# A decoder layer whose TensorE runs each part of the mixing in two steps, with row sums between them

### What does this kernel compute?

```python
h = x @ w_in
q_a, k_a, v_a, q_r, k_r, v_r, g_r, gate_a, gate_b = jnp.split(h, offsets, axis=-1)
attn = sliding_window_attention(q_a, k_a, v_a, sinks)          # window 128, ALiBi, sink logits
ret = head_group_norm(retention_chunkwise(q_r, k_r, v_r), gain) * silu(g_r)
merged = sigmoid(gate_a) * (attn @ w_attn_branch) + sigmoid(gate_b) * (ret @ w_ret_branch)
x = layer_norm(ALPHA * x + merged @ w_out)
# product keys: per head the 16 best sums of two half scores choose 16 experts
q = (x @ w_query).reshape(T, 8, 2, 128)
half_vals, half_idx = top_k(einsum("thpd,pnd->thpn", q, sub_keys), 16)
experts, gates = top16_of_all_sums(half_vals, half_idx)        # gates: softmax
act = gelu(einsum("phkd,pd->phk", expert_down[experts], x))
y = einsum("phk,phkd->pd", gates * act, expert_up[experts])
x = layer_norm(ALPHA * x + y)
```

### Which lines change?

Efforts, parts and their order stay. For TensorE, a part of the kinds in `STEPS` is cut in two (after the first of its two weight halves, source sides or banks), and a `yield` between them lets `up` run there. The list `TENSOR_EFFORT` gives both steps their own point in the count. TensorE also asks for the parts due at g + 1 in round g, where it asked for those due at g, and the rule that ran the first three parts early (`ahead`, `AHEAD`) is gone. ScalarE and VectorE keep their rounds.

```diff
 MIX_START = 9
-AHEAD = 3
 MIX_END = GROUPS - 7
...
+STEPS = {kind: 2 for kind in ("kv", "qa", "qr", "kr", "vr", "gr", "gate", "out", "query", "branch", "ret_out", "ret_scores")}
+TENSOR_EFFORT = [end - (end - begin) * (n - 1 - i) / n for part, begin, end in zip(PARTS, [0, *EFFORT], EFFORT)
+                 for n in [STEPS.get(part[0], 1)] for i in range(n)]
...
-        def spread(g, mix, done, ahead=False):
+        def spread(g, mix, done, efforts=EFFORT):
             share = EFFORT[-1] * (g - MIX_START + 1) / (MIX_END - MIX_START)
-            goal = sum(effort <= share for effort in EFFORT)
-            if ahead:
-                goal = max(goal, min(AHEAD, (g - MIX_START) // 2 + AHEAD + 1))
+            goal = sum(effort <= share for effort in efforts)
             while done[0] < goal:
                 next(mix)
                 done[0] += 1
...
                                     last = pe.matmul(bank[:, u * NT:u * NT + NT], w[:, u, k, :], xT[:, k, :],
                                                      start=k == 0, stop=k == KD - 1)
+                            if u == 0:
+                                yield
                         last.then_inc(bank_full, 1)
...
# ret_scores and ret_out: between their first and their second bank
                         last.then_inc(bank_full, 1)
+                        yield
                         pe.wait_ge(emptied[bank_no(*part, 1)], free(b, *part, 1))
...
# branch
                                 last = pe.matmul(bank[:, side * NT:side * NT + NT], w[:, m % 2, side * 4 + k, :],
                                                  src[:, k, :], start=k == 0, stop=k == 3)
+                            if side == 0:
+                                yield
...
# out
                                     last = pe.matmul(o, merged[:, k, t * P:t * P + P], w[:, u, k, :],
                                                      start=k == 0, stop=k == KD - 1)
+                            if u == 0:
+                                yield
...
                 for g in range(HEAD, GROUPS):
                     if mix:
-                        spread(g, mix, done, ahead=True)
+                        spread(g + 1, mix, done, TENSOR_EFFORT)
                     up(b, g - 1)
```

### What does the profiler show before the change?

One profiled execution on the slowest core, in us unless ns is written; L12 is line 12 of the kernel. 1 busy time (PEld: TensorE's weight loads), 2 busy tenths in 40 slices (PEclk: granted clock), 3 DMA queues, 4 the chain that ended last, 5 costly groups with the idle time before them and its releaser, 6 DMA issues.

```text
span 3297.9 us, 36582 instructions
## 1 busy us (share of the span) xinstructions
PE 2285.6 (69%) x10624; PEld 1240.8 (38%) x10624; DVE 2183.1 (66%) x5201; ACT 807.7 (24%) x2952; POOL 1163.0 (35%) x1028
## 2 busy tenths in 40 slices
PE   8988458787677557788777566877867555555554
PEld 7877224554444223554534133544534201001000
DVE  2226787765568887756477878765567987756444
ACT  2001133222222224222222223322222222222222
POOL 0000333333344333434334433433333444445542
PEclk9999778999888778899978787999988877776777
DMA  4342899999999998999999998999999999999997
GB/s 167 115 153 87 346 375 383 420 421 421 400 418 409 409 382 345 421 421 421 418 395 421 407 412 348 407 421 421 419 396 421 382 421 421 413 420 406 422 421 320
DMA packets 170565, 1238.93 MB, mean 376 GB/s; under 512 B 18928, under 2 KB 19056, under 8 KB 20208
## 3 DMA queue, kind: packets, MB, share of 16 engines
q0 software_dynamic: 147456, 1073.81, 79.1%
q1 hardware_dynamic: 21744, 158.44, 12.1%
q10 hardware_dynamic: 1152, 4.19, 0.3%
HBM read 1232.17 MB, written 4.19 MB: 375 GB/s over the span
## 4 chain that ended last, share of the span: by engine, by line
DMA 39%; PE 24%; DVE 19%; issue 12%; ACT 4%; POOL 2%; DVEq 0%; POOLq 0%; ACTq 0%; SPq 0%
DMA rows<-rows_dram,expert 38%; PE ps L666 10%; PE ps L525 8%; DVE rows L1046 5%; POOL rows L344 2%; PE ps L520 2%; PE ps L630 2%; DVE rest L711 1%; PE ps L617 1%; DMA weights<-weights_dram 1%; DVE laid L991 1%; ACT diag L454 1%; DVE onehot L918 1%; DVE onehot L923 1%; DVE part_e L925 1%
## 5 line engine op out<-in xcount | busy, mean ns | idle before, releaser
L344 POOL DMA_INDIRECT rows<-rows_dram,expert x1024 | 1162.8, 1136 | 2099.5 <-PE ps L666 1476.2
L1046 DVE CUSTOM_DVE_ANT_0 rows<-rows,laid 128x1024 f32<-128x1024 f32 x1024 | 1227.0, 1224 | 730.5 <-DMA rows<-rows_dram,expert 702.0
L666 PE MATMUL ps<-rows,diag 128*32 128x512 f32 x4096 | 1088.2, 748 | 815.4 <-ACT diag L454 815.0
L666 PEld LDWEIGHTS ps<-rows,diag 128*32 128x32 f32 x4096 | 205.0, 125 | 1556.0 <-ACT diag L454 1121.4
L525 PE MATMUL ps<-xT,weights 128*128 128x256 f32 x2880 | 665.5, 391 | 32.0 <-DMA weights<-weights_dram 11.4
L525 PEld LDWEIGHTS ps<-xT,weights 128*128 128x128 f32 x2880 | 556.5, 196 | 187.7 <-issue 88.5
L444 ACT ACTIVATE hact<-hdot 128x2 f32<-128x2 f32 x512 | 103.9, 203 | 1882.5 <-DVE hdot L1046 1882.0
L454 ACT ACTIVATE diag<-const,hact 128x32 f32<-128x32 f32 x1024 | 272.8, 313 | 59.2 <-PE ps L666 43.0
L447 ACT ACTIVATE hact<-hact,gate 128x1 f32<-128x1 f32 x1024 | 245.6, 286 | 16.8
L630 PE MATMUL ps<-weights,merged 128*128 128x128 f32 x1024 | 125.2, 287 | 18.3 <-DVE merged L854 18.3
L520 PEld LDWEIGHTS ps<-weights,xT 128*128 128x128 f32 x1152 | 130.8, 192 | 14.6 <-issue 14.3
(11 more groups left out here) (140 smaller groups left out, 1392.8 us busy)
## 6 DMA issues: line engine op xcount, KB each, us to landing
weights<-weights_dram SPq DMA_DIRECT2D x140, 1024.0 KB, 9.0
rows<-rows_dram,expert POOLq DMA_INDIRECT x1024, 16.1
xT<-xT_dram SPq DMA_DIRECT2D x4, 1024.0 KB, 6.9
x1n<-xn_dram SPq DMA_DIRECT2D x4, 1024.0 KB, 13.4
out_dram<-x ACTq DMA_DIRECT2D x8, 512.0 KB, 8.5
par<-par_dram SPq DMA_DIRECT2D x1, 2308.0 KB, 15.1
const<-const_dram SPq DMA_DIRECT2D x1, 730.0 KB, 8.3
keys<-keys_dram SPq DMA_DIRECT2D x1, 128.0 KB, 14.9
```

The costliest lines, as they stand in the source:

```text
L344: pool.indirect_dma_start(out=rows[:, buf].rearrange("p a d -> p (a d)"), out_offset=None, in_=rows_d, in_offset=bass.IndirectOffsetOnAxis ...
L666: last = pe.matmul(acc[quadrant((s0 + i) % NQ), t, n * 512:n * 512 + 512], diag[:, g % 2, i, :], rows[:, buffer(g, i), 1, n * 512:n * 512 ...
L1046: ins = dve.tensor_tensor_reduce(rows[:, buf, 0, :], rows[:, buf, 0, :], laid[:, first + i, :], 1.0, 0.0, ALU.mult, ALU.add, hdot[:, g % D ...
```

### How fast was the old version?

| | before |
|---|---|
| time, median of 3 runs | 3298.54 us (3293.65 to 3300.14) |
| profiled execution: its own time, and its span | 3299.97 us, 3297.9 us |
| TensorE busy | 2285.6 us (69%) |
| VectorE busy | 2183.1 us (66%) |
| ScalarE busy | 807.7 us (24%) |
| GpSimd busy | 1163.0 us (35%) |
| moved by the DMA engines | 1238.93 MB, mean 376 GB/s |
| mean granted TensorE clock | 0.85 of full speed |
| chain that ended last | DMA 39%, TensorE 24%, VectorE 19%, issue 12%, ScalarE 4%, GpSimd 2% |

### What happened to the run time?

The edit cost 2.2% of the run time.

The changed kernel took 3371.25 us (median of 5 runs, 3366.72 to 3376.4) against 3298.54 us: slower by a ratio of 1.0223, 95% interval 1.0209 to 1.0237. The same 36,582 instructions ran and the same 1238.9 MB moved, now at a mean of 367 GB/s instead of 376.

A forecast was written before the change was run, and what follows sets the result against it. The prediction took DMA, at 420 GB/s over most of each of three passes, to bound the kernel. About 25 us won in the attention against 13 us lost gave -12 us: 3286 us, range 3250 to 3316 us.

The forecast's parts named there:

- DMA bounds the passes, and only the stretches below 420 GB/s can be won: Three gather-and-mix passes: attention at 351 GB/s loses 20 us, normalisation at 366 loses 5; about 75 us at most winnable.
- TensorE's earlier results are worth 25 us in the attention: Attention stretches: results one group earlier win about half of VectorE's 54 us wait for scores, some 25 us.
- Against it stand 12 to 15 us: Normalised-row transposes and, partly, output projection start: TensorE holds one more group, 5 us, costing 12 to 15 us over three passes.
- Cutting a part in two buys nothing where DMA is full: Stretches at 420 GB/s: the ring of five groups swallows a 7.2 us TensorE part ahead of a row sum.
- The strongest rival: Transposes, scores, half scores hold an extra group; DMA dries by 3 us some ten times a pass; about 3320 us; slower: 0.28.

### Why was the prediction wrong?

The forecast was 12 us faster; the kernel became 73 us slower (3371.25 against 3298.54 us).

The main cause: TensorE serves two streams in one order, the mixing of the next block and the row sums that free the buffers of the gathers. In round r it takes its mixing steps ahead of the row sum of group r - 1. One group earlier, and with first halves earlier still by the cut, 21 fillings of a PSUM bank stand where the bank or the operand is given up by another engine only in the same round or one later, and the row sum behind them waits too (two fillings before). Two or three of the ring's five groups are then held. In the stretch read in the retention GpSimd could issue two gathers in 26 us (eight before), DMA moved nothing for 4 us, and the rate over 50 us fell from 421 to 335 GB/s. What shows it: with the dependent steps behind the attention put back (17 of the 21 fillings) and nearly all other steps still early and cut, the kernel took 3286.54 us, 85 us less than the changed one and 12 us less than before.

That TensorE doesn't pass a waiting step by is also what the Trainium skill says, in "PSUM — Partial Sum Buffer", section "Engine vs sequencer instructions": its matmuls start and complete in program order. The trace agrees: in the 9.09 and 5.59 us waits of TensorE no row sum ran, though ScalarE had the small matrices of two groups ready at 1395.9 and 1401.8 us.

Point by point:

- *DMA bounds the passes, and only the stretches below 420 GB/s can be won.* Right before the change, and 75 us was a fair upper bound for the gain (the best kernel tried won 12 us). It was no bound for the loss: a stretch at full rate can fall, and the retention stretch did, from 421 to 335 GB/s.
- *TensorE's earlier results are worth 25 us in the attention, half of the 54 us that VectorE waited for scores.* The number came true, its working did not. The 54.2 us are of the whole execution, and 30.5 of them stand in the first block's mixing, where the change does nothing; the 84.5 us that ScalarE waited for gate products, named beside them, stand there altogether. In the passes it was 23.8 us, and they went whole and not by half: that the two errors cancel is luck. The groups of the attention (0 to 36; group by group, from the ends of VectorE's dot products in the two traces) took 24.4 us less over three passes. It comes mostly from the shift: 20.9 us with the shift alone, 7.8 us with the cut alone. The 7.8 us lie in groups 0 to 16, and both kernels also leave out the early start of the first three parts there; its share was not measured.
- *Against it stand 12 to 15 us, for the transposes of the normalised rows and the start of the output projection.* This is the step that failed. Its kind was right, its size was not: the groups behind the attention took 99.5 us more over three passes (-1.3 + 31.8 + 24.1 + 44.9). The groups for which the term was meant (53 to 92, the output projection and the normalisation among them) lost 24.1 us. The retention, 31.8 us, and the half scores, 44.9 us, had been given nothing.
- *Why they had been given nothing:* a whole part of 7.2 us ahead of a row sum leaves DMA at 421 GB/s, so I took the ring to swallow any delay of that size. A part that computes takes a known 7.2 us. A part that waits ends only when another engine has worked off a later group, and that group's rows must land first. In the changed kernel half scores waited up to 13.0 us, against 4.8 us before. With the eight half scores alone put back, the changed kernel took 3344.17 us instead of 3371.25.
- *Cutting a part in two buys nothing where DMA is full, and costs nothing.* The second half of this did not hold. A first half is also an earlier claim on the PSUM bank of the part. With the cut alone the kernel took 3305.98 us. With the first halves of gate 0 and out 0 no longer early it took 3290.2 us; the lag after the retention fell from 19.2 to 5.3 us, nearly all of it gate 0's doing. The first half held as far as can be seen: from group 16 on, that kernel took 2.5 us more than the one before.
- *The strongest rival, a kernel of about 3320 us because dependent parts hold one more group.* That was the mechanism, but its sum was wrong. Its own price, 3 us ten times in each of three passes, is 90 us: 3298.54 + 90 is about 3389 us, or 3364 us with the 25 us won taken off, and not 3320. Added up rightly it would have stood around the measured 3371.25 us and far outside the stated range. That it comes so near is luck, since neither the 3 us nor the ten was read from a row: there were 21 fillings rather than ten, and they cost unequally, 31.8 us for two places in the retention and 44.9 us for the stretch with the eight half scores. Its list also went by data: the gate's bank, and the second bank of the retention scores, depend on another part through a reused bank.

The two edits don't add up: the shift alone cost 26 us (3325.5), the cut alone 7, both 73. At groups 48 to 53 the lag is 8.3 us with the shift alone, 19.2 with the cut alone and 31.8 with both; the first half of gate 0 holds one, two and three groups there. Much of the rest is at groups 53 to 92, where the cut alone won 6.2 us, the shift alone lost 6.4, and both lost 24.1. There out 0 holds three groups with both edits and two with either one; that this alone makes the difference was not tried.

What was not separated: TensorE's own slowing. Its busy time for the same instructions rose from 2285.6 to 2353.3 us, and from 1400 to 1450 us of the changed kernel its granted clock was 0.81, a mix of its levels of 1.2 and 2.4 GHz, around waits of 9.09 and 5.59 us, where the kernel before had 0.93 from the same group on; the row sum behind the first wait took 3.36 us, against 1.91 us in the kernel before for one with a wait of 1.80 us ahead of it. The Trainium skill, "TensorE: Matmul & The Clock Gate", section "HAM oscillation — how this bites in real kernels", describes the same back and forth in a kernel that waits between bursts; the trace agrees, with 0.81 against 0.93. With the dependent steps put back the mean clock was 0.851 instead of 0.839. So the slowing goes with the waits; how much of the 73 us is its own was not measured.

### What carries over to other kernels?

Where one in-order engine feeds two streams, list for each step the round in which it stands and the round in which its operand and its bank are given up, and count how many ring slots are held while it waits; moving a producer earlier moves its own waits earlier too, and they fall on whatever stands behind it. Look at reused banks as well as at data, and remember that the first half of a cut part claims its bank earlier than the whole did. Then move early only the steps that depend on nothing recent: here that turned 73 us lost into 12 us won, with the cut kept but for two parts and most steps still one group early.

### What did the runs show of the hardware that I had not expected?

The steepness. With the cut alone TensorE waited 35.4 us for the merged branches, against 18.6 us with that first half put back, and this wait cost next to nothing: 0.8 us over the groups concerned. In the retention of the changed kernel two waits of 9.09 and 5.59 us on another engine, with two and three groups of five held, emptied the queue of gathers: DMA moved nothing for 4 us, and a stretch of 50 us lost 20% of its rate (421 to 335 GB/s). The gathers' median time from issue to landing fell from 16.1 to 14.3 us, which fits a shorter queue: the ring's five groups are a reserve that hides a wait until it is used up.
